# Neumann steps of a chunked recurrence over fewer columns, and a new set of instruction orders

### Which function is being tuned?

```python
def step(S, inp):
    r_t, w_t, k_t, v_t, aa_t, bb_t = inp
    sa = jnp.einsum('bhvk,bhk->bhv', S, aa_t)
    S = S * w_t[:, :, None, :] + sa[..., None] * bb_t[:, :, None, :] + v_t[..., None] * k_t[:, :, None, :]
    return S, jnp.einsum('bhvk,bhk->bhv', S, r_t)
...
S_final, y = lax.scan(step, S0.astype(f32), xs)
```

### What does the change do?

In each of the five steps, step `lv` multiplies and adds only the columns from 2^lv on in each block of 64 (62, 60, 56, 48 and 32 columns). ScalarE waits for the last store of the sample state before it writes a scratch area. About half of the numbers in `SHIFT` and `LATER` are replaced, most by values that differ by a few tenths, some by several units; the rules that use them are the same.

```diff
-            ("amat", 0): -0.133,
+            ("amat", 0): -0.118,
...
-            ("neu", 0): -0.043, ("neu", 1): 0.019, ("neu", 2): -0.008, ("neu", 3): -0.038, ("neu", 4): -0.105, ("neu", 5): 0.238,
+            ("neu", 0): -0.035, ("neu", 1): 0.026, ("neu", 2): -0.008, ("neu", 3): -0.04, ("neu", 4): -0.065, ("neu", 5): 0.281,
...
                         pb = PS[open_in(B, (p, "q"))]
+                        n0 = 1 << lv
                         for e in range(8):
                             for hl, pr in enumerate(half):
-                                o = pe.matmul(pb[pr, e * CH:(e + 1) * CH], lhsT=lw[pr, e, :], rhs=QB[i % 2][pr, e, :], start=True, stop=True)
+                                o = pe.matmul(pb[pr, e * CH + n0:(e + 1) * CH], lhsT=lw[pr, e, :], rhs=QB[i % 2][pr, e, n0:CH], start=True, stop=True)
...
                     if lv:
+                        n0 = 1 << lv
                         dve.wait_ge(*(POOL_Q.at(i, "q") if lv == 1 else DVE_NQ.at(i, f"q{lv - 1}")))
-                        dve.tensor_tensor(out=QB[i % 2][:], in0=h8(PS[B.bank((p, "q"))][:, :]), in1=QB[i % 2][:], op=ALU.add)._wait_ge(*PE_NQ.at(i, f"q{lv}")).then_inc(DVE_NQ.sem, 1)
+                        dve.tensor_tensor(out=QB[i % 2][:, :, n0:CH], in0=h8(PS[B.bank((p, "q"))][:, :])[:, :, n0:CH], in1=QB[i % 2][:, :, n0:CH], op=ALU.add)._wait_ge(*PE_NQ.at(i, f"q{lv}")).then_inc(DVE_NQ.sem, 1)
...
                 elif kind == "s_out":
+                    act.wait_ge(*d_s1.at(8))
```

More of the change, by code:

```diff
@@ L570, in build_program @@
[L570 to L576, removed]
@@ new lines, in build_program @@
+            ("gbn", 0): 0.047,
+            ("gf", 0): 3.323,
+            ("gfin", 0): 0.045,
+            ("gsq", 0): 0.356,
+            ("gvar", 0): -0.049,
+            ("h2", 0): -0.302, ("h2", 1): -0.107, ("h2", 10): 0.571, ("h2", 11): 1.301, ("h2", 12): -1.12, ("h2", 13): -1.298, ("h2", 14): -3.046, ("h2", 15): 0.319, ("h2", 16): -0.91, ("h2", 2): 2.226, ("h2", 3): -1.517, ("h2", 4): 0.956, ("h2", 5): -0.45, ("h2", 6): -0.906, ("h2", 7): -0.953, ("h2", 8): -1.05, ("h2", 9): -0.552,
+            ("kk", 0): -0.02, ("kk", 1): 0.071, ("kk", 2): -0.01, ("kk", 3): -0.042,
@@ L590, in build_program @@
+            ("neu", 0): -0.035, ("neu", 1): 0.026, ("neu", 2): -0.008, ("neu", 3): -0.04, ("neu", 4): -0.065, ("neu", 5): 0.281,
+            ("norm", 0): -0.012, ("norm", 1): -0.123,
+            ("out", 0): -0.068,
+            ("plt", 0): 0.283,
+            ("pre", 0): 0.101, ("pre", 1): -0.019, ("pre", 2): -0.078, ("pre", 3): 0.163,
+            ("rs", 0): 7.113, ("rs", 1): 7.337, ("rs", 2): 2.797, ("rs", 3): -1.029,
+            ("s_bh", 0): -0.029,
+            ("s_gn", 0): 0.946,
             ("s_kk", 0): 0.118,
@@ L616, in build_program @@
-            ("xs", 0): 0.56,
-            ("y", 0): 2.645, ("y", 1): 2.773, ("y", 10): 2.593, ("y", 11): 10.48, ("y", 12): 0.975, ("y", 13): 2.105, ("y", 14): 1.398, ("y", 15): 11.289, ("y", 16): 11.985, ("y", 2): 8.25, ("y", 3): 9.435, ("y", 4): 3.13, ("y", 5): 2.894, ("y", 6): 6.856, ("y", 7): 5.472, ("y", 8): 12.381, ("y", 9): -0.419,
+            ("s_pmix", 0): 3.603,
+            ("s_pool", 0): 0.351,
+            ("s_sig", 0): 0.479,
+            ("s_st1", 0): -0.468, ("s_st1", 1): -0.166, ("s_st1", 2): -0.252, ("s_st1", 3): -0.025, ("s_st1", 4): -0.331, ("s_st1", 5): -0.328, ("s_st1", 6): -0.909, ("s_st1", 7): 0.934,
@@ new lines, in build_program @@
+            ("s_st2", 0): 0.089, ("s_st2", 1): -0.27, ("s_st2", 2): 0.175, ("s_st2", 3): -0.294, ("s_st2", 4): 0.751, ("s_st2", 5): 0.147, ("s_st2", 6): -0.315, ("s_st2", 7): 1.791,
+            ("s_tok", 0): 0.084, ("s_tok", 1): 0.281, ("s_tok", 2): -0.446, ("s_tok", 3): 0.055, ("s_tok", 4): -0.323,
+            ("s_tr", 0): 0.313,
+            ("s_yT", 0): 0.306,
+            ("s_z", 0): 0.34,
+            ("sa", 0): 0.124, ("sa", 1): -0.005,
+            ("sig", 0): 0.206, ("sig", 1): 0.337, ("sig", 2): 0.01, ("sig", 3): 0.187,
@@ new lines, in build_program @@
+            ("wl", 0): -5.579, ("wl", 1): -6.672,
+            ("wo", 0): 1.148, ("wo", 1): 2.661, ("wo", 2): -0.306, ("wo", 3): -0.595, ("wo", 4): -1.557, ("wo", 5): -0.183, ("wo", 6): -1.624, ("wo", 7): -0.926,
+            ("x", 0): 0.244, ("x", 1): 0.041,
+            ("xl", 0): 2.026, ("xl", 1): -0.478, ("xl", 10): 8.441, ("xl", 11): -0.853, ("xl", 12): -1.357, ("xl", 13): -1.739, ("xl", 14): -5.819, ("xl", 15): 1.774, ("xl", 2): 2.504, ("xl", 3): 0.125, ("xl", 4): -1.986, ("xl", 5): -1.862, ("xl", 6): -1.809, ("xl", 7): -0.785, ("xl", 8): 6.233, ("xl", 9): -6.402,
@@ new lines, in build_program @@
+                ("gvar", 0): -0.217,
+                ("h2", 0): 1.345, ("h2", 1): -0.503, ("h2", 10): -0.486, ("h2", 11): 0.475, ("h2", 12): 1.661, ("h2", 13): 1.303, ("h2", 14): -0.61, ("h2", 15): 0.398, ("h2", 16): -0.635, ("h2", 2): -0.744, ("h2", 3): -0.364, ("h2", 4): 0.854, ("h2", 5): -2.031, ("h2", 6): -0.823, ("h2", 7): 0.936, ("h2", 8): -0.305, ("h2", 9): -0.195,
+                ("kk", 0): -0.024, ("kk", 1): -0.083, ("kk", 2): 0.203, ("kk", 3): 0.187,
+                ("last", "amat", 14): -0.023, ("last", "amat", 15): 0.346, ("last", "gbn", 12): -0.241, ("last", "gbn", 13): -0.15, ("last", "gbn", 14): -0.384, ("last", "gbn", 15): -0.381, ("last", "gfin", 12): -0.707, ("last", "gfin", 13): -0.444, ("last", "gfin", 14): 0.61, ("last", "gfin", 15): -0.467, ("last", "gsq", 12): 3.069, ("last", "gsq", 13): 3.069, ("last", "gsq", 14): 3.069, ("last", "gsq", 15): 3.069, ("last", "gvar", 12): -0.245, ("last", "gvar", 13): 0.048, ("last", "gvar", 14): 0.039, ("last", "gvar", 15): -0.356, ("last", "m", 26): -0.197, ("last", "m", 27): -0.154, ("last", "m", 28): 0.011, ("last", "m", 29): -0.819, ("last", "m", 30): -0.251, ("last", "m", 31): -0.346, ("last", "neu", 13, 5): -0.126, ("last", "neu", 14, 0): -0.275, ("last", "neu", 14, 1): 0.408, ("last", "neu", 14, 2): 0.304, ("last", "neu", 14, 3): -0.07, ("last", "neu", 14, 4): -0.177, ("last", "neu", 14, 5): -0.288, ("last", "neu", 15, 0): -0.174, ("last", "neu", 15, 1): -0.763, ("last", "neu", 15, 2): -0.507, ("last", "neu", 15, 3): 0.417, ("last", "neu", 15, 4): 0.436, ("last", "neu", 15, 5): 0.989, ("last", "out", 12): -0.219, ("last", "out", 13): 0.377, ("last", "out", 14): -0.214, ("last", "out", 15): 0.264, ("last", "pre", 31): -3.498, ("last", "sa", 26): -0.202, ("last", "sa", 27): 0.009, ("last", "sa", 28): -0.37, ("last", "sa", 29): -0.25, ("last", "sa", 30): 0.154, ("last", "sa", 31): 0.385, ("last", "tr", 14): 0.238, ("last", "tr", 15): 0.123, ("last", "x", 26): 0.461, ("last", "x", 27): -0.294, ("last", "x", 28): 0.014, ("last", "x", 29): -0.203, ("last", "x", 30): 0.055, ("last", "x", 31): 0.539,
@@ L642, in build_program @@
+                ("neu", 0): -0.066, ("neu", 1): -0.079, ("neu", 2): 0.005, ("neu", 3): 0.015, ("neu", 4): 0.073, ("neu", 5): -0.124,
+                ("norm", 0): -0.016, ("norm", 1): 0.103,
+                ("out", 0): 0.013,
+                ("plt", 0): -0.073,
                 ("pre", 0): -0.187, ("pre", 1): 0.586, ("pre", 2): -1.567, ("pre", 3): -3.498,
@@ L646, in build_program @@
                 ("s_lora", 0): 0.041,
-                ("s_norm", 0): -0.056,
+                ("s_norm", 0): -0.055,
                 ("s_out", 0): 0.021,
-                ("s_pmix", 0): -0.1,
-                ("s_pool", 0): 0.071,
+                ("s_pmix", 0): -0.113,
+                ("s_pool", 0): 0.059,
                 ("s_sig", 0): 0.146,
@@ L690, in build_program @@
-                ("neu", 0): -0.467, ("neu", 1): -0.064, ("neu", 2): -0.066, ("neu", 3): -0.033, ("neu", 4): 0.23, ("neu", 5): 0.34,
-                ("norm", 0): -0.024, ("norm", 1): 0.083,
-                ("out", 0): -0.043,
-                ("plt", 0): -0.056,
-                ("pre", 0): -0.151, ("pre", 1): 0.133, ("pre", 2): 0.143, ("pre", 3): -0.159,
-                ("rs", 0): 1.216, ("rs", 1): -0.202, ("rs", 2): 1.836, ("rs", 3): 0.634,
-                ("s_bh", 0): -0.213,
-                ("s_gn", 0): -0.239,
@@ new lines, in build_program @@
+                ("neu", 0): -0.467, ("neu", 1): -0.186, ("neu", 2): -0.066, ("neu", 3): -0.033, ("neu", 4): 0.276, ("neu", 5): 0.326,
+                ("norm", 0): -0.045, ("norm", 1): 0.061,
+                ("out", 0): -0.05,
+                ("plt", 0): -0.137,
+                ("pre", 0): -0.179, ("pre", 1): 0.133, ("pre", 2): 0.143, ("pre", 3): -0.155,
+                ("rs", 0): 0.916, ("rs", 1): -1.207, ("rs", 2): 1.957, ("rs", 3): 0.949,
+                ("s_bh", 0): -0.248,
+                ("s_gn", 0): -0.234,
@@ L699, in build_program @@
+                ("s_kk", 0): 0.138,
                 ("s_lora", 0): 1.418,
-                ("s_norm", 0): 0.348,
-                ("s_out", 0): 0.17,
-                ("s_pmix", 0): -0.043,
+                ("s_norm", 0): 0.221,
+                ("s_out", 0): 0.164,
+                ("s_pmix", 0): -0.057,
                 ("s_pool", 0): -0.23,
```

(57 more changed lines are left out.)

213 lines of the change are left out of this document (86 added, 127 removed).

### What did one profiled run look like?

How to read it: one execution, slowest core, us unless ns; L and a number is a source line. 1 busy time by engine, 2 the same in 40 slices (tenths; PEclk the granted TensorE clock), 3 DMA queues, 4 the chain that set the end, 5 groups by cost and what they waited for, 6 DMA issues and landing times.

```text
span 1030.4 us, 28721 instructions; the slowest of 8 cores (1017.9 to 1030.4 us)
## 1 busy us (share of the span) xinstructions
PE 915.3 (89%) x11747; PEld 535.6 (52%) x11824; DVE 638.2 (62%) x1306; ACT 532.5 (52%) x1094; POOL 182.4 (18%) x247
## 2 busy tenths in 40 slices
PE   2579798998987999998778899999999999999997
PEld 1346565675665766665455445444444444445443
DVE  3784988998899888988665454343324433323466
ACT  2567977787785878786455422411131122223255
POOL 0230434444435424333010000000000000000000
PEclk9779999999999999999888999999999999999999
DMA  8843222212004221032455832531132211100124
GB/s 242 235 154 126 66 76 82 94 64 85 23 24 145 74 74 44 3 98 79 151 166 183 253 115 69 182 104 42 62 123 77 87 42 41 41 21 2 62 85 183
DMA packets 38315, 99.94 MB, mean 97 GB/s; under 512 B 5372, under 2 KB 15514, under 8 KB 38170
## 3 DMA queue, kind: packets, MB, share of 16 engines
q1 hardware_dynamic: 38186, 98.11, 29.7%
HBM read 78.71 MB, written 19.85 MB: 96 GB/s over the span
## 4 chain that ended last, share of the span: by engine, by line
PE 65%; DVE 12%; ACT 9%; issue 7%; DMA 6%; SPq 1%; DVEq 0%; ACTq 0%
PE ps L1453 21%; PE ps L1433 20%; PE ps L1234 5%; PE ps L1414 3%; DMA stgm<-w_down 3%; PE ps L1191 3%; DMA stgw<-w_in 1%; PE ps L1393 1%; DVE WIN L1540 1%; DVE UB L1597 1%; DMA stgp<-g_lora_up 1%; PE ps L1327 1%; PE ps L1252 1%; ACT LW L1859 1%; PE ps L1315 1%
## 5 line engine op out<-in xcount | busy, mean ns | idle before, releaser
L1433 PE MATMUL ps<-H2T,WUP 128*128 128x512 bf16 x997 | 226.9, 379 | 1.6 <-issue 0.2
L1453 PE MATMUL ps<-WDN,actT 128*128 128x512 bf16 x1003 | 225.8, 379 | 2.7 <-ACT WDN L1788 1.6
L1890 ACT ACTIVATE rl<-ps 128x512 bf16<-128x512 f32 x128 | 74.3, 594 | 267.5 <-DVE actT L1657 144.5
L1453 PEld LDWEIGHTS ps<-WDN,actT 128*128 128x128 bf16 x1024 | 99.9, 98 | 121.7 <-issue 2.1
L1433 PEld LDWEIGHTS ps<-H2T,WUP 128*128 128x128 bf16 x1024 | 99.4, 98 | 117.7 <-issue 0.6
L1671 DVE SCALAR_TENSOR_TENSOR X<-ps,rs,X 128x512 f32<-128x512 f32 x128 | 93.1, 747 | 92.5 <-PE ps L1453 92.4
L1657 DVE TENSOR_TENSOR actT<-rl 128x512 bf16<-128x512 bf16 x128 | 52.7, 423 | 155.9 <-PE ps L1453 102.1
L1234 PE MATMUL ps<-hT,WIN 128*128 128x257 bf16 x896 | 123.9, 287 | 27.0 <-DVE hT L1510 8.0
L1234 PEld LDWEIGHTS ps<-hT,WIN 128*128 128x128 bf16 x896 | 86.1, 102 | 54.2 <-issue 16.4
L1820 ACT ACTIVATE TMP<-ps,pder 128x256 f32<-128x256 f32 x112 | 51.7, 472 | 50.2 <-PE ps L1234 49.7
L1602 DVE TENSOR_TENSOR QB<-ps,QB 128x512 bf16<-128x512 f32 x80 | 54.7, 683 | 14.8 <-PE ps L1327 14.7
(11 more groups left out here) (260 smaller groups left out, 1620.9 us busy)
## 6 DMA issues: line engine op xcount, KB each, us to landing
stgm<-w_up SPq DMA_DIRECT2D x32, 512.0 KB, 3.9
stgm<-w_down SPq DMA_DIRECT2D x32, 512.0 KB, 4.2
stgw<-w_in SPq DMA_DIRECT2D x9, 1024.0 KB, 11.2
xin<-x SPq DMA_DIRECT2D x16, 512.0 KB, 4.8
xo<-x SPq DMA_DIRECT2D x16, 512.0 KB, 3.7
x<-xo SPq DMA_DIRECT2D x16, 512.0 KB, 3.0
X<-x SPq DMA_DIRECT2D x16, 512.0 KB, 5.5
y<-X SPq DMA_DIRECT2D x16, 512.0 KB, 2.7
```

Of the source, the lines that this page charges most:

```text
L1433: o = pe.matmul(pb[:, :], lhsT=WUP[fb % 2][:, c, fc * 128:(fc + 1) * 128], rhs=H2T[g][:, c, :], start=(c == 0), stop=(c == 7))
L1453: o = pe.matmul(pb[:, :], lhsT=actT[:, fc, k * 128:(k + 1) * 128], rhs=WDN[fb % 2][:, fc, dh * 512:(dh + 1) * 512], start=(fc == 0), stop= ...
L1890: act.activation(out=rl[o % 2][:, :], in_=PS[B.bank(p)][:, :], func=AF.Relu)._wait_ge(*PE_UP.at(o, "p")).then_inc(ACT_UP.sem, 1)
```

### What were the times without the change?

| what | value |
|---|---|
| time, median of 3 runs | 1026.23 us |
| time of the profiled execution | 1031.91 us |
| span of its slowest core | 1030.4 us |
| TensorE matmul busy | 915.3 us (89%) |
| VectorE busy | 638.2 us (62%) |
| ScalarE busy | 532.5 us (52%) |
| GpSimd busy | 182.4 us (18%) |
| granted TensorE clock, mean | 0.965 |

### Faster or slower?

The kernel now needs 1.4% more time.

The changed kernel took 1041.55 us (median of 5 runs, 1038.33 to 1042.91) against 1027.84 us before: ratio 1.0135, 95% interval 1.0107 to 1.0162. It is 1.35% slower. In some later sessions the chip disturbed single runs of several kernels; ratios leave those runs out, and a median stands beside its ratio where it matters.

A forecast was written before the change was run, and what follows sets the result against it. It took VectorE and TensorE, both without room from about 40 to 500 us, as the bound. From a ceiling of about 8 us of VectorE it expected 5 us from narrowing plus 1 us from new orders: 1020.2 us, range 1011 to 1028.

The forecast's parts named there:

- VectorE saves 8.2 us: Interleaved recurrence and projections, 40 to 500 us: additions skip 496 elements per tile, 0.51 us per tile, 8.2 us of VectorE.
- TensorE saves up to 3.6 us: Products of the narrowed steps: wholly in proportion to columns, 0.22 us less per tile, 3.6 us in all.
- this case: Products of the narrowed steps: if the weight loads set the pace, TensorE gains nothing.
- 5 us of it reach the end: Stage from 40 to 500 us: of a ceiling of about 8 us of VectorE, 5 us expected from the narrowing.
- The new orders give 1 us: Orders of instructions over the kernel: the new ones were expected to give 1 us.
- The other side: Worse-fitting orders open waits in the MLP and hand-over near 500 us; time 1032 us; chance 0.09 slower by over 0.5%.
- The new wait of ScalarE is harmless: ScalarE's wait for the last store of the sample state: costs nothing, or a microsecond if the store lands late.

### Why was the prediction wrong?

The prediction was 1020.2 us (1011 to 1028), with 9 chances in 100 for slower by over half a per cent; the kernel took 1041.55 us, 1.35% more than before.

**The main cause is the new set of instruction orders, not the narrowed steps.** With the narrowed steps alone and all old orders the kernel took 1024.37 us (ratio to before 0.9979, 0.9961 to 0.9998); with the new orders alone, at full width, it took 1041.09 us (1.0145, 1.0106 to 1.0184).

- *VectorE saves 8.2 us.* Right: the 80 additions went from 683 to 579 ns, 8.3 us.
- *TensorE saves up to 3.6 us.* It saved nothing. The 16 products of a step take 0.41 to 0.42 us whether they have 62 or 32 columns, as they did with 64. The prediction named this case, that something other than the columns sets their pace, and counted on more.
- *5 us of it reach the end.* Mis-sized: about 2 us did (1024.37 against 1026.41 us in that session). The waits of VectorE for the products did not get shorter: with the narrowed steps alone they were 7.1 us in the mean over the cores, 6.7 us before.
- *The new orders give 1 us.* This is the step that failed, by sign and by some 15 us; the 1 us was taken from no row. The other side was named with the right cause, orders that fit the chip worse, at 1032 us and a small chance, but at the wrong places: I expected the MLP and the hand-over near 500 us. The MLP took 446.3 us from output tile 15 to the end against 446.9 us; the loss lies ahead of it.
- *The new wait of ScalarE is harmless.* Right: the store is issued at 408 to 420 us, and ScalarE comes to the wait at 490 to 504 us.

Two parts of the orders were isolated. First, SyncE's sequence of transfers: put back alone it returned 6.7 us (1034.82 us, ratio 1.0070); put alone into the narrowed kernel it cost 5 us (1029.41 against 1024.37 us). Its worst place is one: two input loads of 512 KB each go out together with a state reload near 270 us.
Second, the order of the compute engines at the start. With the old start put back, in a kernel that also had SyncE's old sequence, the time fell from 1034.82 to 1026.76 us (ratio 1.0070 to 1.0016). The new start alone in the narrowed kernel made it 1028.74 and 1030.79 us. Up to 3 us of this belong to a wait of VectorE for a transfer that only these mixed kernels have; by the moment at which the first output tile is done, 2.2 to 3.9 us are left without it. TensorE is idle for 12.4 us from 100 to 150 us in the changed kernel, 9.2 us with the old compute orders and the same transfers: 1.4 us of the difference is a stop for instructions that no kernel with the old start has, and the rest could not be put down to one wait. Which of the new offsets costs the time was not isolated.

Some 2 to 4 us stay open: with both parts old and the other offsets new the ratio was 1.0016 (0.9994 to 1.0038), against 0.9979 (0.9961 to 0.9998) with all orders old. The intervals overlap, the mean over all cores is 1020.6 against 1018.4 us, and no run separates what is left.

### What carries over to other kernels?

A re-searched order is a change of its own: time it apart from the change that it was fitted to, since here it hid a gain of 2 us under a loss of 15. Judge an order of transfers by what else uses the DMA engines, instructions included: a burst of 1.3 MB while TensorE runs through small products cost 5.7 us, more than the 2 us that the narrowing gave. The packets of the instruction queue stand in the trace, so a stop in "issue" can be held against them before anything is inferred. Where cores with the same program differ by 18 us, compare their timelines at one instruction: the difference shows the stall by itself.

### What was not expected of the hardware?

TensorE can stop for "issue" with all operands ready, 0.4 to 3.65 us, at fixed places of its program some 125 matmuls or a multiple of that apart. All 289 stops of over 0.4 us in nine kernels ended 1.1 to 1.9 us after a 16 KB packet of instructions had ended. At the place near 275 us, with 824 to 1280 KB of data started in the 5 us before that packet, the stop was 1.25 to 3.65 us in the changed kernel; with 256 to 432 KB, in the kernel before, it was 0.62 us at most. The longest stop was paid again in clock, 0.62 and 0.53 in the two stretches of 2 us behind it; stops of 1.25 to 2.23 us at that place left the clock at 1.00.

Sixteen products of 64x64 weights take 0.41 to 0.42 us from 32 to 64 columns. With 0.19 us for the last, they start about 15 ns apart, (0.42 - 0.19) / 15. The Trainium skill, "TensorE: Matmul & The Clock Gate", section "Wait — 56ns, not 53.3ns?", says that a small matmul has a floor from start to start, about 25 ns, however few its columns. The trace agrees that columns stop mattering; its 15 ns, in pairs on the two halves of the rows, lies below the 25 ns of the Trainium skill.

The additions on VectorE took 669, 651, 618, 552 and 406 ns in the mean for 496, 480, 448, 384 and 256 elements, 683 ns for 512, so the shortest step saves over half of what is saved.
